# Taking every filler product out of TensorE's program in a two-layer decoder step

**Profiler page.** How to read it: one execution, slowest core, us unless ns; L and a number is a source line. 1 busy time by engine, 2 the same in 40 slices (tenths; PEclk the granted TensorE clock), 3 DMA queues, 4 the chain that set the end, 5 groups by cost and what they waited for, 6 DMA issues and landing times.

```text
span 3766.8 us, 55199 instructions
## 1 busy us (share of the span) xinstructions
PE 3602.3 (96%) x22697; PEld 3290.3 (87%) x22697; DVE 1459.1 (39%) x1537; ACT 718.8 (19%) x1065; POOL 1200.6 (32%) x662
## 2 busy tenths in 40 slices
PE   9988899899999989999999999999998999999997
PEld 7666667688898979999999999939996999999997
DVE  3055498634352064312121337945215521312133
ACT  3044323122211131201010112132122110101010
POOL 2011011323131304444444445603230444444442
PEclk9999999999899999999999999999999999999998
DMA  2000255643425232111111111361424111111111
GB/s 93 34 12 28 64 173 175 125 126 113 137 68 183 86 145 82 47 46 45 45 50 45 45 51 49 97 132 46 174 83 179 44 47 45 45 45 51 45 45 62
DMA packets 89905, 302.00 MB, mean 80 GB/s; under 512 B 11225, under 2 KB 12458, under 8 KB 83090
## 3 DMA queue, kind: packets, MB, share of 16 engines
q1 hardware_dynamic: 72498, 203.54, 17.2%
q0 software_dynamic: 17248, 96.12, 7.3%
HBM read 272.63 MB, written 28.03 MB: 80 GB/s over the span
## 4 chain that ended last, share of the span: by engine, by line
PE 83%; DVE 7%; issue 3%; ACT 3%; POOL 2%; DMA 2%; POOLq 0%; SPq 0%; DVEq 0%; ACTq 0%
PE ps L654 53%; PE ps L623 6%; PE ps L2359 2%; PE ps L638 2%; PE ps L728 2%; PE ps L1905 1%; PE ps L887 1%; PE ps L1530 1%; PE ps L1910 1%; PE ps L906 1%; PE ps L1521 1%; PE ps L1532 1%; PE ps L1486 1%; POOL w_hi L307 1%; DMA w_raw<-wallb 1%
## 5 line engine op out<-in xcount | busy, mean ns | idle before, releaser
L307 POOL TENSOR_TENSOR w_hi<-w_raw,ones 128x1024 fp32r<-128x1024 f32 x190 | 460.3, 2422 | 1268.3 <-PE ps L654 1149.2
L654 PE MATMUL ps<-h_hi,w_hi 128*128 128x344 f32 x2928 | 622.8, 321 | 6.4 <-POOL w_lo L308 3.7
L654 PE MATMUL ps<-h_lo,w_hi 128*128 128x344 f32 x2928 | 621.7, 321 | 0.0
L654 PE MATMUL ps<-h_hi,w_lo 128*128 128x344 f32 x2928 | 618.6, 320 | 0.0
L654 PEld LDWEIGHTS ps<-h_hi,w_hi 128*128 128x128 f32 x2928 | 492.9, 188 | 7.6 <-issue 7.6
L308 POOL TENSOR_TENSOR w_lo<-w_raw,w_hi 128x1024 fp32r<-128x1024 f32 x190 | 492.5, 2592 | 14.9
L654 PEld LDWEIGHTS ps<-h_lo,w_hi 128*128 128x128 f32 x2928 | 496.1, 189 | 0.0
L654 PEld LDWEIGHTS ps<-h_hi,w_lo 128*128 128x128 f32 x2928 | 488.1, 188 | 0.0
L654 PE MATMUL ps<-a_hi,w_hi 128*128 128x344 f32 x1536 | 326.2, 321 | 0.0
L654 PE MATMUL ps<-a_lo,w_hi 128*128 128x344 f32 x1536 | 325.9, 320 | 0.0
L654 PE MATMUL ps<-a_hi,w_lo 128*128 128x344 f32 x1536 | 324.3, 319 | 0.0
(11 more groups left out here) (508 smaller groups left out, 4376.4 us busy)
## 6 DMA issues: line engine op xcount, KB each, us to landing
w_raw<-wallb SPq DMA_DIRECT2D x224, 512.0 KB, 3.2
xT<-vpool SPq DMA_DIRECT2D x128, 256.0 KB, 2.9
xT<-kpool SPq DMA_DIRECT2D x64, 256.0 KB, 3.1
xT<-kpool POOLq DMA_DIRECT2D x64, 256.0 KB, 3.8
xT<-cmk POOLq DMA_DIRECT2D x16, 1024.0 KB, 5.1
la<-cmv POOLq DMA_DIRECT2D x14, 1024.0 KB, 7.3
w<-wall SPq DMA_DIRECT2D x13, 1024.0 KB, 6.3
x<-x_spill SPq DMA_DIRECT2D x48, 270.0 KB, 13.1
```

The source lines that it names most:

```text
L307: S["pool"].link(nc.gpsimd.tensor_tensor(w_hi[:, s], w_raw[:, s], one, ALU.mult))
L654: ins = nc.tensor.matmul(ps[:, 3 * (j % 2) + n, 0:N3], wt[:, k, :], src[:, k, n * N3:(n + 1) * N3], start=(k == chunks[0] and n_pass == 0) ...
```

**Starting point.**

| what | value |
|---|---|
| median of three runs | 3778.67 us (3767.95 to 3781.65) |
| the profiled execution: time, span | 3768.45 us, 3766.8 us |
| TensorE busy, mean granted clock | 3602.3 us (96% of the span), 0.984 |
| share of TensorE in the chain that ended last | 83% |
| records of filler products (line 367) | 122, two for each product |
| filler ahead of the sums of layer 1's norm | 3.39 us from 2241.23, then 0.58 us idle until VectorE |
| filler ahead of layer 1's xq | 4.47 us from 2696.99, then 1.14 us idle until GpSimd |
| filler behind layer 0's cross-attention | 6.09 us from 1393.19, then 1.43 us idle until VectorE |
| filler ahead of the last norm's sums | 3.39 us from 3736.38, then 0.70 us idle until VectorE |

**Reference program.**

```python
mkv = [mem_kv(mem_prompt, l, P) for l in range(DEPTH)]      # rmsnorm(mem) @ w_xkv
for l in range(DEPTH):
    h = rmsnorm(x, P['norm_mix'][l])
    out = even_mixer(h, ...) if l % 2 == 0 else odd_mixer(h, ...)   # delta rule + attention / conv module
    x = x + out
    x = x + cross_attn(rmsnorm(x, P['norm_x'][l]), mem_k[l], mem_v[l], l, P)
    x = x + mlp(rmsnorm(x, P['norm_f'][l]), l, P)
y = rmsnorm(x, P['norm_out'])

def rmsnorm(x, g):
    return x * lax.rsqrt(jnp.mean(x * x, axis=-1, keepdims=True) + EPS) * g

def cross_attn(h, mk, mv, l, P):
    q = (h @ P['w_xq'][l]).reshape(B, L, H_X, DH_X)
    p = softmax(einsum('blhd,bmhd->bhlm', q, mk) * DH_X ** -0.5)
    return einsum('bhlm,bmhd->blhd', p, mv).reshape(B, L, D_MODEL) @ P['w_xo'][l]
```

**Modification.** The helper `keep_busy` and all of its calls are deleted. Nothing else is changed: no wait, no signal, no other product.

```diff
-        def keep_busy(pe, count, bank=7):
-
-            for _ in range(count):
-                nc.tensor.matmul(ps[:, bank, 0:320], ident[:], vec[:, 0:320], start=True, stop=True)
-
         def pe_norm(pe, n, width):
-            keep_busy(pe, 6)
             pe_sums(pe, n, width)
             (pe_spread_thirds(pe, n) if n in FROM_PSUM else pe_spread(pe, n, width))
-            if n != 10:
-                keep_busy(pe, 7)
...
                     spread(behind_x(r)[s - 1])
-                    if r == ROUNDS - 1 and s >= 3:
-                        keep_busy(pe, 1)
                     pe.wait_ge(gd["xc"], 6 * r + s)
...
                 values(n)
-            keep_busy(pe, 11, bank=0)
             pe.wait_ge(xa["oc"], 8 * l + 10)
...
                 pe_memory(pe, l)
-                keep_busy(pe, 8)
                 pe_product3(pe, f"xq{l}", 2, h_hi, h_lo, by_chunk(nm_out, OUT0[X_NORM[l]]))
```

**Outcome.** The kernel now needs 0.59% more time.

| | before | without fillers |
|---|---|---|
| median | 3778.67 us | 3798.13 us |
| lowest to highest of 11 runs | 3763.86 to 3787.75 us | 3789.03 to 3804.85 us |
| ratio, 95% interval | 1 | 1.0059 (1.0047 to 1.0071) |
| span of the profiled execution | 3766.8 us | 3798.9 us |
| mean granted clock in it | 0.984 | 0.972 |

The kernel became slower by 0.59%, some 22 us by the ratio of the runs (the two medians lie 19.5 us apart). Its mean granted clock is 0.969 to 0.975 in all 11 runs; in 17 runs of the kernel before, timed beside the experiments, it is 0.979 to 0.985. The profiled execution of before was one of its quickest, so the two traces lie further apart (32 us) than the runs do. TensorE has 122 records less and is busy for 2 us longer: the time that the fillers took came back as slower products.

The account below looks back on a forecast made before the run. TensorE, busy for 96% of the span, was taken to bound the kernel. Zero direct gain and slower products after longer idle stretches summed to about 11 us lost; it forecast 3,788 us, range 3,775 to 3,802 us.

Parts of the forecast that it names:

- No direct gain from 33 us less work: All 122 filler records: some 33 us of TensorE work goes, none on the path, so the direct gain is zero.
- layer 0's query product: Layer 0's xq, waiting for GpSimd's split: idle grows from 2.59 to 7.1 us, priced at 1 us.
- layer 1's first product: Layer 1's first product, waiting for VectorE: idle grows from 1.80 to 5.8 us, priced at 2.6 us.
- The long idle stretches at a few us each: Layer 0's and 1's xq, layer 1's first product, behind cross-attentions: longer idle slows following products, 1 to 2.6 us each.
- a 4.75 us gap: In cross-attention: two groups took 3.78 and 4.61 us after it, 2.05 and 3.74 after 1.15 us idle; cost 2.6 us.
- layer 1's query product: Layer 1's xq: idle grows to about 5.6 us, priced at 2.6 us.
- The rival of 5 us at each of seven places: Seven long stretches: longer recovery, 5 us each, nothing absorbing it, about 3,814 us; slower by over 0.5% had chance 0.18.
- 2 to 3 us in all on the norms and the delta rule's last round: Norms and the delta rule's last round together: priced at 2 to 3 us for lengthened idle stretches.

**Why the prediction was right in direction and range, and too small.**

**The main cause.** Without the four single fillers in the last round of the delta rule, TensorE stands idle for 0.69 us in each of the steps 3 to 6, waiting for ScalarE. Right behind the first of these gaps its clock falls to the lower level (granted clock 0.52 over 45 us, 1.00 before) and stays there until the products that close the round, so a step takes 13.25 us in place of 7.40 us and the round loses 19.7 us. With these four put back alone, and the other 57 left out, the kernel took 3781.86 us and the ratio to before fell from 1.0059 to 1.0015: about 17 of the 22 us are theirs (10 to 23 by the intervals).

**No direct gain from 33 us less work: right.** Each filler ended before the work that TensorE waited for next. At layer 0's query product the idle time grew from 2.59 to 5.54 us, ahead of layer 1's first product from 1.80 to 4.96 us (7.1 and 5.8 us were forecast), each ended by the same engine as before.

**The long idle stretches at a few us each: right in sum, not place by place.** The prediction took 2.6 us from a 4.75 us gap that was in the trace already, and came to 8 or 9 us for the stretches outside the delta rule. The slow groups are there (1.06 us in place of 0.63 for three products). All 57 fillers outside the delta rule together were worth a ratio of 1.0015 (1.0002 to 1.0027), 1 to 10 us. By the traces, layer 1's query product lost the 2.6 us that it was given. Layer 1's first product lost 4.4 us, since the slow clock also held TensorE's sums of the norm ahead of it, on which the work that it waits for depends. Layer 0's query product, given 1 us, lost nothing. The rival of 5 us at each of seven places would have been 35 us and fell with the same ratio.

**"2 to 3 us in all on the norms and the delta rule's last round": the term that failed.** The round alone lost 19.7 us. The prediction gave no reason for the small price; it had sized the other places by the long idle stretches that their fillers leave, and here the gap is under 1 us. What counted is how long the clock stays low behind the gap: behind the long stretches the large products were at full clock again after three to seven groups, and in this round the clock did not come back for some 44 us. With the fillers of steps 5 and 6 alone put back, no gap was left in those two steps and a step still took 13.4 us: once low, the clock did not rise for a covered gap. With those of steps 3 and 4 alone the fall came in step 5, and the round lost 9.2 us in place of 19.7: the loss is set by the first of these gaps that stands open.

**The range and the chances.** The terms add up to 10 to 11 us, and the time forecast, 3,788 us, stands 9 us over that of before. The measured 3798.13 us lies inside the range, but some three quarters of the loss came from a place that the sum gave under 3 us, so that the range held it is in good part luck. 0.79 stood on a change within 0.5%; it was 0.59% (0.47 to 0.71%). With the round sized at its 17 to 20 us the sum would have been 25 to 28 us, and that bound would have been passed.

**What was there to be seen.** In the slices of the profile before, the granted clock is 9 tenths or more everywhere but at the very end and from 942 to 1036 us, where it is 8 while TensorE is busy for over nine tenths. The low clock there is not in the round, which runs at 1.00, but just behind it: from 990.40 to 1024.50 us the granted clock is 0.50 with TensorE busy for 31.39 of 34.10 us, and the last idle time ahead of that is 0.32 us (at 984.02). So the trace of before already had a long stretch at the lower clock without a long wait in front of it. That could have warned against pricing places by the long waits alone; it did not show that this round would fall.

**Gap or missing work.** With no filler, but with each step's attention-value products moved ahead of its wait, the clock stayed full, a step took 6.50 us, and the kernel was at 1.0012 (0.9997 to 1.0027) of the time before. The work was that of the changed kernel; only its order was changed, which closed the gap.

The Trainium skill describes a case near this one on its page TensorE: Matmul & The Clock Gate, section "A second HAM failure mode: psum-queue depth-cycling": in another kernel, short idle times of TensorE between groups of products, coming often, made the clock go back and forth between its levels. The trace agrees that short gaps can come ahead of a fall, here 0.69 us in each step; it differs in that the clock did not go back and forth but fell at the first of them and stayed at the lower level over four steps.

**Left open.** Why these gaps let the clock fall and others don't is not shown. In the same round's first step gaps of 0.71 and 0.58 us left it full, and so did one of 0.78 us ahead of the closing products when useful work was moved. No run varied the length of a gap, or the products around it. With the four fillers taken out of the kernel before, the loss was 12 us with a wide interval (ratio 1.0010 to 1.0053), while its trace shows the same fall of the clock in the same step and the same 19.7 us in the round. In that trace 4.7 us came back ahead of and in layer 0's query product, so what the round loses need not all reach the end. Why the runs scatter so, from 3773 to 3806 us, was not followed up.

**What to carry to other kernels.**

A filler that is off the critical path can still be worth its place, and its worth here could not be read from its length or from the length of the gap that it covers: ask what TensorE does after the gap, and price the whole stretch at the lower clock until the first row that is seen at full speed again. Where fillers look removable, look for useful products that can be issued ahead of the wait; here four of them in the gap held the clock, without the filler's own time. Where gaps follow each other, cover all of them from the first on: with the first two of four covered, the clock fell at the third and about half of the loss was saved; with only the last two covered, nothing was.

**What was not expected of the hardware.**

TensorE's clock fell right behind a gap of 0.69 us, and then stayed low with TensorE busy for 94% of 45 us, while gaps of 0.71 and 0.58 us in the same round's first step left it full. Fillers at that low clock (1.38 us each) did not raise it. In contrast the idle stretches of about 5 us ahead of the large products cost three to seven slow groups each.
